# The last quarter of three residual additions, and of the output, in two halves

## What was changed

The last quarter (1,1) of the addition is made in two halves of 256 columns, by a new function, in both functions that add. At the three joints ScalarE squares only the first half of that quarter. VectorE squares the second half itself, with a sum into a new column of the tile norm_parts (which grows from 20 to 24 columns; both sizes round up to the same room in SBUF), and puts the three sums of block 1 together with one small operation more. The output's last quarter is stored as two halves, so there are five stores and not four. The additions ahead of the first block's feed-forward part and ahead of layer 0's attention keep the old code.

```
+LAST_HALVES = slice(512, 768), slice(768, 1024)
+
+def act_norm_parts(k, tag, ready, halved=False):
     for m, c in PARTS:
+        last = halved and (m, c) == (1, 1)
+        at = LAST_HALVES[0] if last else part(c)
+        k.nc.scalar.wait_ge(*(ready(m, c, 0) if last else ready(m, c)))
+        k.nc.scalar.activation(k.junk_rows[:, m, at], k.res[:, m, at], ACT.Square,
                                accum_out=k.parts[:, 2 * m + c:2 * m + c + 1]).then_inc(*k.norm_sq_act.at(tag, m, c))
+
+def dve_add_last(k, ps, key):
+    dve = k.nc.vector
+    for h, at in enumerate(LAST_HALVES):
+        dve.tensor_tensor(k.res[:, 1, at], ps[:, 256 * h:256 * h + 256], k.res[:, 1, at], ALU.add).then_inc(
+            *(k.res_added.at(*key, 1, 1) if h else k.res_added.at(*key, 1, 1, 0)))
+
+def dve_norm_halved(k, tag, added):
+    dve, x = k.nc.vector, k.parts
+    rows = k.res[:, 1, LAST_HALVES[1]]
+    dve.wait_ge(*k.res_added.by(*added, 1, 1))
+    dve.scalar_tensor_tensor(out=k.junk_rows[:, 1, LAST_HALVES[1]], in0=rows, scalar=1.0, in1=rows, op0=ALU.mult, op1=ALU.mult,
+                             accum_out=x[:, 20:21]).then_inc(*k.norm_sq_dve.at(tag, 1))
+    for m in range(MT):
+        dve.wait_ge(*k.norm_sq_act.by(tag, m, 0))
+        dve.tensor_scalar(x[:, 4 + m:5 + m], x[:, 2 * m:2 * m + 1], 1.0 / D, EPS, ALU.mult, ALU.add).then_inc(*k.norm_part.at(tag, m))
+        dve.wait_ge(*k.norm_part.by(tag, m))
+        if m:
+            dve.wait_ge(*k.norm_sq_dve.by(tag, 1))
+            dve.scalar_tensor_tensor(out=x[:, 21:22], in0=x[:, 20:21], scalar=1.0 / D, in1=x[:, 5:6], op0=ALU.mult,
+                                     op1=ALU.add).then_inc(*k.norm_part.at(tag, m, "half"))
+            dve.wait_ge(*k.norm_part.by(tag, m, "half"))
+        dve.wait_ge(*k.norm_sq_act.by(tag, m, 1))
+        dve.scalar_tensor_tensor(out=x[:, 6 + m:7 + m], in0=x[:, 2 * m + 1:2 * m + 2], scalar=1.0 / D, in1=x[:, 21:22] if m else x[:, 4:5],
+                                 op0=ALU.mult, op1=ALU.add).then_inc(*k.norm_mean.at(tag, m))
...
-    for m, c in PARTS:
+    for m, c in PARTS[:3]:
         act.wait_ge(*k.res_added.by("ffn1", m, c))
         act.dma_start(k.out[0, m * P:(m + 1) * P, part(c)], k.res[:, m, part(c)]).then_inc(*k.stored.at(m, c))
-    act.wait_ge(*k.stored.by(MT - 1, 1))
+    for h, at in enumerate(LAST_HALVES):
+        act.wait_ge(*(k.res_added.by("ffn1", 1, 1) if h else k.res_added.by("ffn1", 1, 1, 0)))
+        act.dma_start(k.out[0, P:2 * P, at], k.res[:, 1, at]).then_inc(*k.stored.at(1, 1, h))
+    act.wait_ge(*k.stored.by(1, 1, 1))
```

More of the change, by code:

```diff
@@ L140, in memory @@
         self.squares = self.sb("squares", [P, 16])
-        self.parts = self.sb("norm_parts", [P, 20])
+        self.parts = self.sb("norm_parts", [P, 24])
         self.head_cols = self.sb("head_cols", [P, 16])
@@ L711, in part @@
     return slice(512 * c, 512 * c + 512)
-def act_norm_parts(k, tag, ready):
+LAST_HALVES = slice(512, 768), slice(768, 1024)
+def act_norm_parts(k, tag, ready, halved=False):
     for m, c in PARTS:
-        k.nc.scalar.wait_ge(*ready(m, c))
-        k.nc.scalar.activation(k.junk_rows[:, m, part(c)], k.res[:, m, part(c)], ACT.Square,
+        last = halved and (m, c) == (1, 1)
+        at = LAST_HALVES[0] if last else part(c)
+        k.nc.scalar.wait_ge(*(ready(m, c, 0) if last else ready(m, c)))
+        k.nc.scalar.activation(k.junk_rows[:, m, at], k.res[:, m, at], ACT.Square,
                                accum_out=k.parts[:, 2 * m + c:2 * m + c + 1]).then_inc(*k.norm_sq_act.at(tag, m, c))
+def dve_add_last(k, ps, key):
[21 more added lines that the diff above has]
+                                 op0=ALU.mult, op1=ALU.add).then_inc(*k.norm_mean.at(tag, m))
 def dve_norm_means(k, tag):
@@ L940, in dve_add_parts @@
         dve.wait_ge(*(k.part_made.by(*key, m, c) if (m, c) != (1, 1) else k.used.by(*last)))
+        if (m, c) == (1, 1):
+            dve_add_last(k, k.psum_c[:, D * m + 512 * c:D * m + 512 * c + 512], key)
+            continue
         r = k.res[:, m, part(c)]
@@ L2371, in dve_out @@
         dve.wait_ge(*(k.used.by("out", layer, c, 0) if m else k.part_made.by("out", layer, m, c)))
+        if (m, c) == (1, 1):
+            dve_add_last(k, k.psum_b[:, 512:1024], ("out", layer))
+            continue
         r = k.res[:, m, part(c)]
@@ L3875, in scalar_program @@
         mixer(k)
-        act_norm_parts(k, f"ffn{layer}", lambda m, c: k.res_added.by("out", layer, m, c))
+        act_norm_parts(k, f"ffn{layer}", lambda *at: k.res_added.by("out", layer, *at), True)
         act_norm_first(k, f"ffn{layer}")
@@ L3880, in scalar_program @@
         if layer == 0:
-            act_norm_parts(k, "mla", lambda m, c: k.res_added.by("ffn0", m, c))
-    for m, c in PARTS:
+            act_norm_parts(k, "mla", lambda *at: k.res_added.by("ffn0", *at), True)
+    for m, c in PARTS[:3]:
         act.wait_ge(*k.res_added.by("ffn1", m, c))
         act.dma_start(k.out[0, m * P:(m + 1) * P, part(c)], k.res[:, m, part(c)]).then_inc(*k.stored.at(m, c))
-    act.wait_ge(*k.stored.by(MT - 1, 1))
+    for h, at in enumerate(LAST_HALVES):
+        act.wait_ge(*(k.res_added.by("ffn1", 1, 1) if h else k.res_added.by("ffn1", 1, 1, 0)))
+        act.dma_start(k.out[0, P:2 * P, at], k.res[:, 1, at]).then_inc(*k.stored.at(1, 1, h))
+    act.wait_ge(*k.stored.by(1, 1, 1))
 def vector_program(k):
@@ L3997, in vector_program @@
         dve_out(k, layer)
-        dve_norm_means(k, f"ffn{layer}")
+        dve_norm_halved(k, f"ffn{layer}", ("out", layer))
         dve_norm_second(k, f"ffn{layer}")
@@ L4003, in vector_program @@
         if layer == 0:
-            dve_norm_means(k, "mla")
+            dve_norm_halved(k, "mla", ("ffn0",))
             dve_norm_second(k, "mla")
```

## The program it belongs to

```
h = rmsnorm(x, norm_mix[i])
...
x = x + concatenate([o_mix, o_mem]) @ w_out[i]
x = x + conv_ffn(rmsnorm(x, norm_ffn[i]), ffn_w_up[i], ffn_conv_w[i], ffn_conv_b[i], ffn_w_down[i])
```

## Where the time went without the edit

| what | before |
|---|---|
| median of 3 runs | 1309.43 us (1309.23 to 1309.9) |
| the profiled execution's own time | 1309.24 us |
| its span, from the first to the last instruction | 1307.8 us |
| PE busy | 1288.1 us (98%) |
| DVE busy | 978.5 us (75%) |
| ACT busy | 693.0 us (53%) |
| POOL busy | 174.4 us (13%) |
| granted TensorE clock, mean | 1.000 of full speed |

### Profiler output for the unedited kernel

The page is one execution under the profiler, slowest core; times in us unless marked ns, Lnnn a source line. Parts: engine busy times, 40 slices in busy tenths (PEclk is TensorE's granted clock), DMA queues, the critical chain, the costliest instruction groups (busy, mean ns, idle before and its releaser), DMA issues.

```text
span 1307.8 us, 19955 instructions
## 1 busy us (share of the span) xinstructions
PE 1288.1 (98%) x7894; PEld 1120.6 (86%) x7894; DVE 978.5 (75%) x1545; ACT 693.0 (53%) x1016; POOL 174.4 (13%) x242
## 2 busy tenths in 40 slices
PE   8999999999999999999999999999999989999999
PEld 8988999878998898888888877888888867888887
DVE  6457488879646747766667777798888887888888
ACT  5345456535525546633334755655555775655553
POOL 8000030022000000200001231000000160000000
PEclk9999999999999999999999999999999999999999
DMA  9532455522643536476665633366665512376672
GB/s 324 177 122 67 163 175 180 182 77 97 234 169 131 207 127 197 139 200 191 188 201 161 201 131 105 94 198 192 193 193 173 195 52 81 115 206 187 189 203 83
DMA packets 208797, 212.60 MB, mean 163 GB/s; under 512 B 7489, under 2 KB 155923, under 8 KB 208704
## 3 DMA queue, kind: packets, MB, share of 16 engines
q1 hardware_dynamic: 205632, 206.25, 50.2%
q0 software_dynamic: 2480, 4.02, 0.9%
q10 hardware_dynamic: 592, 1.05, 0.2%
HBM read 210.25 MB, written 1.05 MB: 162 GB/s over the span
## 4 chain that ended last, share of the span: by engine, by line
PE 69%; DVE 5%; ACT 2%; issue 1%; POOL 1%; ACTq 0%; DVEq 0%; POOLq 0%
PE psum_b L2206 9%; PE psum_a L2206 9%; PE psum_b L2209 5%; PE psum_a L2209 5%; PE psum_c L529 4%; PE psum_c L530 4%; PE psum_c L531 4%; PE psum_a L529 3%; PE psum_a L531 3%; PE psum_a L530 3%; PE psum_b L529 3%; PE psum_b L531 3%; PE psum_b L530 3%; DVE w_lo L478 1%; PE psum_c L2729 1%
## 5 line engine op out<-in xcount | busy, mean ns | idle before, releaser
L468 ACT ACTIVATE w_hi<-raw 128x2048 fp32r<-128x2048 f32 (+3 forms) x231 | 368.3, 1631 | 24.5 <-PE psum_b L531 12.9
L478 DVE TENSOR_TENSOR w_lo<-raw,w_hi 128x2048 fp32r<-128x2048 f32 (+3 forms) x154 | 342.0, 2237 | 44.6 <-ACT w_hi L468 42.0
L2206 PE MATMUL psum_b<-x,w_hi 128*128 128x512 f32 x528 | 165.6, 395 | 0.0
L2206 PE MATMUL psum_a<-x,w_hi 128*128 128x512 f32 x522 | 164.1, 396 | 0.0
L2209 PEld LDWEIGHTS psum_b<-x,w_lo 128*128 128x128 f32 x528 | 99.2, 188 | 23.2
L491 DVE TENSOR_TENSOR w_lo<-raw,w_hi 128x512 fp32r<-128x512 f32 (+1 forms) x159 | 116.3, 735 | 2.6 <-ACT w_hi L468 2.6
L2209 PEld LDWEIGHTS psum_a<-x,w_lo 128*128 128x128 f32 x522 | 98.0, 188 | 22.8
L2288 POOL CAST ffn_hidden_hi<-ffn_h 128x256 fp32r<-128x256 f32 x66 | 51.0, 772 | 485.3 <-DVE ffn_h L2275 330.3
L2244 ACT ACTIVATE ffn_pre<-ffn_both,cols 128x256 f32<-128x256 f32 x88 | 50.3, 601 | 113.0 <-DVE ffn_both L2256 113.0
L529 PE MATMUL psum_c<-w_hi,ffn_hidden_hi 128*128 128x512 f32 x264 | 103.5, 392 | 0.6 <-DVE ffn_hidden_lo L2280 0.5
L2209 PE MATMUL psum_b<-x,w_lo 128*128 128x256 f32 x528 | 103.7, 278 | 0.0
(11 more groups left out here) (552 smaller groups left out, 3023.7 us busy)
## 6 DMA issues: line engine op xcount, KB each, us to landing
raw<-in_ffn_w_up_dram SPq DMA_DIRECT2D x88, 512.0 KB, 5.1
raw<-in_w_in_dram SPq DMA_DIRECT2D x39, 1024.0 KB, 5.4
raw<-in_w_gu_dram SPq DMA_DIRECT2D x44, 512.0 KB, 5.1
raw<-in_ffn_w_down_dram SPq DMA_DIRECT2D x44, 512.0 KB, 3.5
raw<-in_w_down_dram SPq DMA_DIRECT2D x22, 512.0 KB, 3.4
raw<-in_w_br_ssm_dram SPq DMA_DIRECT2D x8, 1024.0 KB, 5.0
raw<-in_w_xkv_dram SPq DMA_DIRECT2D x8, 1024.0 KB, 6.4
raw<-in_w_out_dram SPq DMA_DIRECT2D x8, 1024.0 KB, 5.7
```

The lines of the kernel that those rows point to most:

```text
L468: act.activation(k.w_hi[:, s, 0:size], k.raw[:, s, 0:size], ACT.Copy).then_inc(*k.rounded.at(*key))
L478: dve.tensor_tensor(k.w_lo[:, s, 0:size], k.raw[:, s, 0:size], k.w_hi[:, s, 0:size].bitcast(F32), ALU.subtract).then_inc(*k.split.at(*key))
L2206: pe.matmul(ps[:, 512 * j:512 * j + 512].rearrange("p (n t) -> p n t", n=2), hi[j], k.X_both[:, :, kt, :], start=kt == 0, stop=False, skip ...
```

## Timing with the edit

The edit hardly moved the run time (+0.12%).

The changed kernel takes 1310.91 us in the median (1310.28 to 1311.47), beside 1309.45 us of the kernel before in the same session (1308.87 to 1310.1). The ratio is 1.0012, with a 95% interval from 1.0006 to 1.0017: 1.46 us or 0.11% longer, inside the 0.2% that were called no change. Forecast were 1310.5 us and a loss of 1.1 us.

The account below looks back on a forecast made before the run. PE, busy in 98% of the span, was taken to bound the kernel, through its waits at three joints. Three times 0.37, 1.1 us, plus nothing for the output, gave 1310.5 us, 0.08% slower, range 1309.3 to 1311.6.

Parts of the forecast that it names:

- block 0's mean at T+1.14: Joints: counting from T, the last addition's start, block 0's mean would start at T+1.13 instead of T+0.61, 0.52 us late.
- so PE waits for block 1's strand, by a mere 0.15: PE's transposes at joint 1: block 1's first piece could start at 835.12 but starts at 835.27, a slack of 0.15 us.
- The joint's term: Each of three joints: block 0's mean 0.52 us late, less 0.15 of slack at PE, loses 0.37 us.
- both strands say the same: Joints: block 0's strand would be 0.37 us later and block 1's 0.35, so 0.37 was taken.
- the end is therefore set by when the first store began and by the bytes: Output: DMA is full at 383 GB/s to the end, so splitting the last store changes nothing; booked at 0.
- bounds of −0.28 and +0.06: Output: half the data time less the later issue, or an issue that always ends 2.17 us later.
- The second half's issue: Output: the last half store would be issued at about 1305.69, 0.06 us later than the whole one.
- The full queue: Output: the queue ahead lasts until about 1306.87, so a half store's sooner landing by 0.3 us brings nothing.
- The joints do not gain: Rival at the joints: ScalarE's halved last square saves 0.26 us each, 0.8 in all, some 1308.4 us; chance 0.05.
- GpSimd does not pay: Rival at the joints: roots beside VectorE's small operations slow by up to 0.32 us, 0.69 a joint, 1311.5; chance 0.14.
- Nothing is given back: Rival behind the joints: a later stage where PE waits absorbs the delay, giving 1309.5 to 1310.0 us; chance 0.14.
- The clock: Rival at the joints: longer PE idling lowers the clock, at least 2.5 us, to 1311.9 and above; chance 0.02.

Follow-up runs that it names:

- unused square ahead: Kernel before plus a VectorE square of the last 256 columns, sum unused, ahead of both means at each joint: 1310.77 us beside 1309.77.
- unused square between: Kernel before plus a VectorE square of the last 256 columns, sum unused, between block 0's and block 1's means: 1309.81 us beside 1309.77.
- mean first: Changed kernel with VectorE's square moved behind block 0's mean: 1309.86 us, beside 1309.77 for the kernel before.
- output alone: Kernel before with only the output changed, last addition in halves and each half stored by itself: 1309.67 us beside 1309.67.

## Review

### Why the prediction was right, and where its sizes were off

**The mechanism is shown.** Block 0's mean, which depends on nothing in the second half, stands behind the square in VectorE's list; the unused square ahead, the unused square between and the mean first say so together. The steps came where they were put: the two halves of the addition over at T+0.76 (forecast 0.75), the square at T+0.79, block 0's mean at T+1.14 (forecast 1.13), ScalarE waiting for the root, the roots back to back, the first transpose at T+2.92 (forecast 2.9), block 1's scaling 0.29 late (forecast 0.35).

**The slack was mis-sized.** The step "so PE waits for block 1's strand, by a mere 0.15" was read from two weight loads. It is 0.10 by the two strands, and the chain says the same: five transposes in 0.78 instead of 0.88 to 0.89. In the changed kernel the loads run 0.11 apart without a wait, and the fifth starts at 835.27. The two rows behind it, from the timelines of PE, begin with the fifth product, of the changed kernel and of the kernel before:

```profile
835.27 0.25 PEld L844 LDWEIGHTS psum_c<-ident,normed_rows 128*128 128x128 f32 x2
...
835.38 0.38 PE L844 MATMUL psum_c<-ident,normed_rows 128*128 128x128 f32 x2
...
835.28 0.44 PE L810 MATMUL psum_c<-ident,normed_rows 128*128 128x128 f32 x2
```

The load comes at T+3.31, 0.39 later than before, close to the forecast T+3.29. But its product starts at 835.38, 0.11 behind it, where before the fifth load and its product start together (835.27 and 835.28). A load that could have started 0.15 sooner moved the five transposes' end by only 0.10 to 0.11. The joint's term was 0.37 and measured 0.43; three of them 1.1 and 1.3. Nor do "both strands say the same": block 1's alone would give 2.67 + 1.53 = 4.20, 0.29 longer than before, and is hidden behind block 0's.

**The output was mis-sized.** The step "the end is therefore set by when the first store began and by the bytes" left out the pieces' size. It was booked at 0 with bounds of −0.28 and +0.06; the change and the output alone both show +0.13, outside them. The second half's issue was mis-sized too: it was put 0.06 later than the whole store's, and comes at 1306.78, T+0.92, where the whole store's came at T+0.72; it follows right behind the first half's issue, which lasts 0.43. The full queue did decide against the store's latency, and halving the addition cost nothing that stands out. Both terms were put too low and none of it cancelled: 1.1 us were forecast, 1.42 are in the trace. By the rule from the Trainium skill, "DMA: Bandwidth & Descriptors", section "Anatomy of one DMA — SWDGE (gpsimd) path", given there for DMAs that GpSimd issues, a half store would have ended sooner; the output alone, whose stores ACT issues, ended 0.13 later, and the measurement decides.

**The rivals.** The joints do not gain: with the second square taken away altogether they gain 0.04, not 0.26. GpSimd does not pay in the change: its slowest root takes 571 ns. Nothing is given back: from joint to joint to the last addition the changed kernel takes 188.98, 96.42 and 188.50, the kernel before 188.52, 96.01 and 188.03. Each stretch is 0.41 to 0.47 longer, about one joint's loss. The first and the last carry this: in the six kernels that have the joints of before they lie within 0.07 (188.51 to 188.55 and 188.03 to 188.10). The middle one, in which PE has its longest waits, lies between 95.50 and 96.01 in the same six, so its 0.41 alone would show nothing. The clock stayed at 1.00.

### What to carry to other kernels

Work moved to an engine that waits is free only if it stands where the engine waits: the same square cost 0.38 us a joint ahead of block 0's mean and 0.02 behind it. Where two strands meet, write down for both how far each is ahead, and take the slack from the work that ends last rather than from its loads; relieving the later strand pays only up to that slack, here 0.10 by the rule; the most that a run showed is 0.04. A store split at the end of a kernel should keep its pieces and its rows: 1 KB pieces cost 0.10 here, two stores of 64 rows 0.83.

### What the runs showed of the hardware

- Stores of 64 rows moved 201 GB/s with the DMA engines busy for 0.88 of the time, those of 128 rows 375 to 383.
- Stores in pieces of 1 KB moved 331 to 340 GB/s, in pieces of 2 KB 375 to 383, at a share of about 1 in both.
- A root on GpSimd took 0.67 beside VectorE's square of 256 columns and 0.56 beside one of 128. The Trainium skill, "GPSIMD Engine Reference", section "1. Specifications", says that GpSimd shares its SBUF interfaces with VectorE and contends with operations with two SBUF inputs. The square is one, and the first number agrees; why 128 columns do not show it stays open.
- The reading of an accumulated sum takes 0.08 on VectorE and no start of its own: the square's reading and the next operation both start at 833.10.
